# A hybrid decoder layer on eight cores: rotated heads transposed by DMA instead of TensorE, and the retention score matrix and inner product moved later in the unit

**Profiler page.** One profiled execution on the slowest core, in us unless ns is written; L12 is line 12 of the kernel. 1 busy time (PEld: TensorE's weight loads), 2 busy tenths in 40 slices (PEclk: granted clock), 3 DMA queues, 4 the chain that ended last, 5 costly groups with the idle time before them and its releaser, 6 DMA issues.

```text
span 748.3 us, 13815 instructions; the slowest of 8 cores (738.2 to 748.3 us)
## 1 busy us (share of the span) xinstructions
PE 620.6 (83%) x4109; PEld 308.5 (41%) x4180; DVE 551.6 (74%) x1413; ACT 329.3 (44%) x525; POOL 287.4 (38%) x188
## 2 busy tenths in 40 slices
PE   0155764999799999998999889999999999999963
PEld 0022321444344544454445434444444544444431
DVE  1001353778598898899899648987888998899987
ACT  0040214336444664444447435745644654445431
POOL 4001022244254444444456104444444444455442
PEclk9997877999899999999899979999999999999987
DMA  8999996569473333323535676562262223223231
GB/s 167 188 181 175 190 256 156 130 174 147 84 207 78 87 110 92 79 81 97 201 109 142 195 241 185 131 193 78 69 199 79 78 78 78 79 78 99 79 93 56
DMA packets 67225, 97.67 MB, mean 131 GB/s; under 512 B 43808, under 2 KB 49184, under 8 KB 64576
## 3 DMA queue, kind: packets, MB, share of 16 engines
q1 hardware_dynamic: 60352, 81.58, 39.9%
q0 software_dynamic: 6800, 15.21, 13.1%
HBM read 79.99 MB, written 24.38 MB: 139 GB/s over the span
## 4 chain that ended last, share of the span: by engine, by line
PE 51%; DVE 14%; DMA 10%; another core or an unknown queue 10%; issue 7%; ACT 4%; SPq 2%; DVEq 1%; POOLq 0%; ACTq 0%
PE ps L309 26%; PE ps L345 10%; PE ps L326 6%; DMA xt<-wout 3%; DMA mixT<-mixed 2%; PE ps L333 2%; DMA tabt<-tabs 2%; ACT Eb L692 2%; DVE rA L774 2%; DVE sg L789 2%; PE ps L371 2%; DMA srs<-xT_s 1%; DVE Sst L960 1%; DVE rc L811 1%
## 5 line engine op out<-in xcount | busy, mean ns | idle before, releaser
L345 PE MATMUL ps<-wog,mixT 128*128 128x512 bf16 x525 | 127.2, 397 | 17.3 <-DVE gS L976 10.5
L1048 POOL TENSOR_TENSOR qkr<-rA,rB 128x1024 bf16<-128x1024 f32 x33 | 83.2, 2522 | 109.1 <-DVE rB L782 109.1
L1029 POOL TENSOR_TENSOR ot<-ot,lnb_bc 128x1024 f32<-128x1024 f32 x32 | 75.6, 2363 | 95.7 <-ACT ot L666 54.7
L1035 POOL TENSOR_TENSOR scr<-scr,smalls_s 128x1 f32<-128x1 f32 x33 | 45.6, 1383 | 148.9 <-DVE scr L847 146.8
L345 PEld LDWEIGHTS ps<-wog,mixT 128*128 128x128 bf16 x528 | 53.0, 101 | 84.7 <-issue 27.8
L326 PE MATMUL ps<-hT,wsb_q 128*128 128x512 bf16 x242 | 62.5, 406 | 8.9 <-ACT hT L607 7.0
L309 PE MATMUL ps<-wsb_vr,hT 128*128 128x512 bf16 x261 | 64.2, 389 | 5.5 <-DMA wsb_vr<-w_vr 5.1
L309 PE MATMUL ps<-wsb_gr,hT 128*128 128x512 bf16 x261 | 64.1, 390 | 3.9 <-DMA wsb_gr<-w_gr 3.6
L697 ACT ACTIVATE Eb<-ps 128x1024 bf16<-128x1024 f32 x30 | 30.7, 1024 | 76.9 <-PE ps L371 76.9
L309 PE MATMUL ps<-wsb_kr,hT 128*128 128x512 bf16 x250 | 62.9, 394 | 1.9 <-DMA wsb_kr<-w_kr 1.0
L774 DVE TENSOR_TENSOR rA<-ps,tabt 128x1024 f32<-128x1024 f32 x33 | 39.9, 1209 | 31.9 <-PE ps L309 22.8
(11 more groups left out here) (147 smaller groups left out, 1106.5 us busy)
## 6 DMA issues: line engine op xcount, KB each, us to landing
xT_s<-xT SPq DMA_DIRECT2D x8, 2048.0 KB, 9.4
xt<-xp SPq DMA_DIRECT2D x32, 512.0 KB, 4.3
yp<-ot SPq DMA_DIRECT2D x31, 512.0 KB, 3.1
tabt<-tabs SPq DMA_DIRECT2D x33, 128.0 KB, 3.9
wog<-wada POOLq DMA_DIRECT2D x2, 1024.0 KB, 16.7
sld<-wada POOLq DMA_DIRECT2D x2, 1024.0 KB, 43.5
cch<-wada POOLq DMA_DIRECT2D x2, 1024.0 KB, 50.0
sld<-srT SPq DMA_DIRECT2D x8, 256.0 KB, 4.7
```

Of the source, the lines that this page charges most:

```text
L345: ins = e.matmul(bank(2 + nh), mixT[:, kc, :], wog[:, kc, nh * 512:(nh + 1) * 512], start=kc == 0, stop=kc == 7)
L1029: e.tensor_tensor(o, o, lnb_bc[:], ALU.add).then_inc(p_yout, 1)
L1035: e.tensor_tensor(rsl, vpl, smalls[:, 16:17], ALU.pow).then_inc(p_rsl, 1)
L1048: e.tensor_tensor(qkr[:].rearrange("p h d -> p (h d)"), rA[:], rB[:], ALU.add).then_inc(p_qk, 1)
```

**Starting point.**

| what | value |
|---|---|
| time, median of 3 (lowest to highest) | 745.78 us (745.54 to 750.86) |
| profiled execution, its own time | 749.86 us |
| span of its slowest core (all cores 738.2 to 748.3) | 748.3 us |
| mean granted clock of TensorE, the eight cores | 0.950 to 0.959 |
| TensorE busy | 620.6 us (83%) |
| VectorE busy | 551.6 us (74%) |
| ScalarE busy | 329.3 us (44%) |
| GpSimd busy | 287.4 us (38%) |
| chain that ended last | PE 51%, DVE 14%, DMA 10%, another core or an unknown queue 10%, issue 7%, ACT 4% |

**Reference program.**

```python
q_r = _rotary(q_r, pos_p)
k_r = _rotary(k_r, pos_p) * (HEAD_DIM_R ** -0.5)
...
# _retention_chunk, 128 rows at a time, S carried along
s = jnp.einsum('bihd,bjhd->bhij', qf, kf) * dmat[None]
intra = jnp.einsum('bhij,bjhe->bihe', s, vf)
inter = jnp.einsum('bihd,bhde->bihe', qf, Sf) * q_decay[None, :, :, None]
S_new = jnp.exp(log_gamma * L)[None, :, None, None] * Sf + jnp.einsum(
    'bjhd,bjhe->bhde', kf * k_decay[None, :, :, None], vf)
...
mixed = jnp.concatenate([o_a * jax.nn.silu(g_a), o_r * jax.nn.silu(g_r)], axis=-1)
y = mixed @ w_out
x = LayerNorm(alpha * x + gate * y)
```

**Modification.** The transposes of the rotated heads leave TensorE, and their copy leaves ScalarE, for all units but the first; SP issues a DMA transpose from `qkr` to `qkrT` (`turn_heads`) once the heads are added and the inner product of the unit has read the old ones. On TensorE a prompt unit now begins with the attention scores and the state update, then both projections q and k of the next unit, and only then the score matrix and the inner product. VectorE masks the score matrix after the state update and rotates the next unit's heads right behind it; the gating of the output is split in two halves. GpSimd adds the rotated heads ahead of the group's reciprocal root. The hunk left out declares the semaphore `d_qt`.

```diff
--- before.py
+++ after.py
...
@@ -354,8 +354,10 @@
             out_half(1).then_inc(t_y, 1)
 
         def score_matrix(u):
-            e.wait_ge(a_qkrT, at(u))
-            if u > 0:
+            if u == 0:
+                e.wait_ge(a_qkrT, 1)
+            else:
+                e.wait_ge(d_qt, 16 * u)
                 e.wait_ge(v_gc, u)
             for h in range(4):
                 ins = e.matmul(bank(6, h * 128, (h + 1) * 128), qkrT[:, 4 + h, :], qkrT[:, h, :], start=True, stop=True)
@@ -440,6 +442,7 @@
         e.wait_ge(d_c1, 80)
         qk_transposes(0)
         e.wait_ge(d_wi["va"], 16)
+        e.wait_ge(v_rot, 1)
         project(0, 1, "va", t_zva)
 
         for u in range(U + 1):
@@ -447,18 +450,29 @@
             nxt = u + 1 < U
             if live and u != SM:
                 n = UNITS[u][1]
-                score_matrix(u)
+                e.wait_ge(a_T, T_BEFORE[u])
+                if u > 0:
+                    e.wait_ge(v_mixA, u)
+                scores(u, "c", t_Sc)
                 e.wait_ge(p_ks, at(u))
                 e.wait_ge(a_vr, at(u))
-                e.wait_ge(a_T, T_BEFORE[u])
                 for h in range(4):
                     ins = e.matmul(bank(7, h * 128, (h + 1) * 128), ks_b[:, h, :], vr_b[:, h, :], start=True, stop=True)
                 ins.then_inc(t_dS, 1)
-                if u > 0:
-                    e.wait_ge(v_mixA, u)
-                scores(u, "c", t_Sc)
                 if nxt:
+                    if u == 0:
+                        e.wait_ge(a_qkrT, 1)
+                    e.wait_ge(v_rot, at(u))
                     project(u + 1, 0, "qr", None)
+                    e.wait_ge(a_va, at(u))
+                    project(u + 1, 1, "kr", t_zqk)
+                score_matrix(u)
+                if n > 0:
+                    e.wait_ge(a_Ec, prompts(u))
+                    scores(u, "p", t_Sp)
+                if u == 1:
+                    e.wait_ge(v_sg, at(u))
+                    gate_columns()
                 e.wait_ge(v_P, at(u))
                 if n > 0:
                     e.wait_ge(a_Sbf, carried(u - 1))
@@ -467,15 +481,6 @@
                         e.matmul(bank(6, h * 128, (h + 1) * 128), qkrT[:, h, :], Sbf[:, h, :], start=True, stop=False)
                     ins = e.matmul(bank(6, h * 128, (h + 1) * 128), Pr[:, h, :], vr_b[:, h, :], start=n == 0, stop=True)
                 ins.then_inc(t_u, 1)
-                if nxt:
-                    e.wait_ge(a_va, at(u))
-                    project(u + 1, 1, "kr", t_zqk)
-                if n > 0:
-                    e.wait_ge(a_Ec, prompts(u))
-                    scores(u, "p", t_Sp)
-                if u == 1:
-                    e.wait_ge(v_sg, at(u))
-                    gate_columns()
                 if nxt:
                     e.wait_ge(v_S, prompts(u))
                     project(u + 1, 7, "vr", t_zvr)
@@ -495,18 +500,15 @@
                     attend(u, n)
                 if nxt:
                     chunk_in_seven(u, 0)
-                    if u in TSLOT:
-                        qk_transposes(u + 1)
                     if u > 0:
                         e.wait_ge(v_gy0, u)
                     project(u + 1, 2, "ga", None)
-                    if u not in TSLOT:
-                        qk_transposes(u + 1)
                     if u > 0:
                         e.wait_ge(v_gy, u)
                     project(u + 1, 3, "gr", t_zg)
                     chunk_in_four(u)
                     chunk_in_seven(u, 2)
+                    e.wait_ge(v_rot, at(u + 1))
                     project(u + 1, 1, "va", t_zva)
             elif live:
                 score_matrix(u)
@@ -709,7 +712,6 @@
                 if nxt:
                     if todo:
                         evacuate_T(*todo[0], 7)
-                    evacuate_qkrT(u + 1)
                     tanh_gates(u + 1)
                     for index, (g, c) in enumerate(todo[1:]):
                         evacuate_T(g, c, 4 if index == 0 else 7)
@@ -812,7 +813,7 @@
                                              sg[:, u % 2, 512 + h * 128:640 + h * 128], ALU.subtract, ALU.mult)
             ins.then_inc(v_gc, 1)
 
-        def gate_out(u):
+        def gate_out_first(u):
             e.wait_ge(t_y0, at(u))
             if u in (0, SM, SM + 1):
                 if u == 0:
@@ -822,6 +823,8 @@
             if u >= 2:
                 e.wait_ge(d_y[u % 2], 16 * (u // 2))
             e.tensor_tensor(ot[:, u % 2, 0:512], bank(2), gbc[:, 0:512], ALU.mult).then_inc(v_gy0, 1)
+
+        def gate_out_second(u):
             e.wait_ge(t_y, at(u))
             e.tensor_tensor(ot[:, u % 2, 512:1024], bank(3), gbc[:, 512:1024], ALU.mult).then_inc(v_gy, 1)
 
@@ -944,7 +947,8 @@
             nxt = u + 1 < U
             if live and u != SM:
                 n = UNITS[u][1]
-                retention_weights(u)
+                if not nxt:
+                    retention_weights(u)
                 silu_gates(u)
                 e.wait_ge(a_Ec, prompts(u))
                 limit_prompt("c")
@@ -960,12 +964,18 @@
                         ins = e.scalar_tensor_tensor(Sst[:, h, :], Sst[:, h, :], float(GAM[h] ** 128),
                                                      bank(7, h * 128, (h + 1) * 128), ALU.mult, ALU.add)
                     ins.then_inc(v_S, 1)
-                group_stats(u)
-                group_centre(u)
                 if nxt:
+                    retention_weights(u)
                     rotate_cos(u + 1)
                     rotate_sin(u + 1)
-                if n > 0:
+                    if n > 0:
+                        e.wait_ge(a_Ep, with_prev(u))
+                        limit_prompt("p")
+                group_stats(u)
+                if u >= 2 and nxt:
+                    gate_out_first(u - 1)
+                group_centre(u)
+                if not nxt:
                     e.wait_ge(a_Ep, with_prev(u))
                     limit_prompt("p")
                 if u == 1:
@@ -978,10 +988,13 @@
                     e.wait_ge(a_esink, 1)
                 if u == U - 1:
                     attention_finish(u)
-                    gate_out(u - 1)
+                    gate_out_first(u - 1)
+                    gate_out_second(u - 1)
                 else:
+                    if u == 1:
+                        gate_out_first(0)
                     if u > 0:
-                        gate_out(u - 1)
+                        gate_out_second(u - 1)
                     attention_finish(u)
                 if u > 0:
                     residual(u - 1)
@@ -1043,8 +1057,10 @@
         def rotate_add(u):
             e.wait_ge(v_rot, at(u))
             if u > 0:
-                e.wait_ge(t_qkr, u)
+                e.wait_ge(t_qkr, 1)
                 e.wait_ge(p_ks, u)
+                if u > 1:
+                    e.wait_ge(d_qt, 16 * (u - 1))
             e.tensor_tensor(qkr[:].rearrange("p h d -> p (h d)"), rA[:], rB[:], ALU.add).then_inc(p_qk, 1)
 
         def decay_keys(u):
@@ -1090,9 +1106,10 @@
                 if u >= 2:
                     e.wait_ge(v_Ec, prompts(u))
                     affine_bias(u - 2)
+                if nxt:
+                    rotate_add(u + 1)
                 group_rstd(u)
                 if nxt:
-                    rotate_add(u + 1)
                     decay_keys(u + 1)
                 if u > 0:
                     row_rstd(u - 1)
@@ -1157,6 +1174,14 @@
             if u > 0:
                 e.wait_ge(t_y, u)
             e.dma_start(out=mixT[:], in_=mixed[:], transpose=True).then_inc(d_mt, 16)
+
+        def turn_heads(u):
+            e.wait_ge(p_qk, at(u))
+            if u - 1 == SM:
+                e.wait_ge(t_us, 16)
+            else:
+                e.wait_ge(t_u, u)
+            e.dma_start(out=qkrT[:], in_=qkr[:].rearrange("p h d -> p (h d)"), transpose=True).then_inc(d_qt, 16)
 
         def load_state(it):
             if it >= NSL:
@@ -1209,6 +1234,7 @@
             elif u >= 2:
                 store_y(u - 2)
             if live and u != SM and u < U - 1:
+                turn_heads(u + 1)
                 turn_mixed(u)
             if u == SM:
                 load_gate(1)
```

More of the change, by code:

```diff
@@ L270, in sems @@
         return [sem(n) for n in names.split()]
-    d_c0, d_bc, d_c1, d_c2, d_ln, d_xl, d_kc, d_vc, d_out, d_kf, d_vf, d_sp, d_gbc, d_c3, d_mt = sems(
-        "d_c0 d_bc d_c1 d_c2 d_ln d_xl d_kc d_vc d_out d_kf d_vf d_sp d_gbc d_c3 d_mt")
+    d_c0, d_bc, d_c1, d_c2, d_ln, d_xl, d_kc, d_vc, d_out, d_kf, d_vf, d_sp, d_gbc, d_c3, d_mt, d_qt = sems(
+        "d_c0 d_bc d_c1 d_c2 d_ln d_xl d_kc d_vc d_out d_kf d_vf d_sp d_gbc d_c3 d_mt d_qt")
     d_wa = [sem("d_wa%d" % k) for k in range(6)]
```

**Forecast.** TensorE was taken to set the pace, VectorE close behind. From 746 us, 19 came off for the transposes and 9 came back for the new wait: 736 us, range 722 to 753.

**Outcome.** Run time went up by 5.1%.

The changed kernel takes 785.56 us (median of 4, 782.31 to 790.08) against 748.32 us of the kernel before in the same session: a ratio of 1.0511, 95% interval 1.046 to 1.0563. It is slower by 37 us. The forecast was 736 us.

What follows compares the result with a forecast made beforehand.

Steps and rivals of the forecast that it cites:

- The new wait: Before TensorE's inner product: waiting for VectorE's mask product costs some 0.55 us in half of 31 units, 9 us back.
- more when VectorE comes late: Same wait before the inner product: TensorE loses over 0.55 us if VectorE is late; no size given.
- What leaves TensorE: Eight transposes a unit leave TensorE, the pacing engine: 0.61 us, 31 times, at most 19 us saved.
- several us of slack in quiet stages: DMA-turned heads land 3.7 us after issue, rotated early and needed late in the next slot: several us of slack.
- the slower side: Turned heads late from busy DMA, VectorE holding the inner product 1.2 us: 31 x 1.2 = 37 minus 19, about 760; chance 0.20.

**Why the prediction was wrong.**

The main cause is the new order of the unit, not the DMA turn. It puts the score matrix and the inner product behind both projections on TensorE, and the mask product between them behind the state update on VectorE; TensorE then waits 36.6 us for the mask behind the start (from 215 us on), where it waited 12.2 us in the kernel before and 6.8 us with the DMA turn in the old order. By the mean span of the eight cores, 39.0 us were lost: 11.0 with the DMA turn alone, which loses 15.5 us in the crowded start and gains 4.8 us later, and 28.0 more with the order on top of it. The first five units lost 14.6 of the 39.0 us, the units behind them (5 to 32) 24.0.

- **The new wait.** The forecast priced it at 0.55 us in half of 31 units, 9 us. This step failed: the wait grew by 24.4 us. In the half that the forecast counted, units where VectorE is ready in time, it was close: fourteen waits of 0.73 to 0.77 us, 10.3 us together (such a unit became 1.02 us longer in all). For the other half it said "more when VectorE comes late" and put no price on it, because the unit that it had looked at waited 0.76 us already. There VectorE comes late, and the mask now stands in its line behind the gates, the limit of the scores and the state update (1.22, 0.69 and 0.88 us in unit 26), so that TensorE idled 2.22 us in that unit; in the kernel before, the mask came first in the unit. Twelve such waits, of 0.99 to 4.74 us, make 26.3 us, some 14 us more than the kernel before waited in these units. Moving the score matrix up between the projections gave back 8.6 us of span, moving the mask up as well 14.9 us. Of the 28.8 us that the order costs in units 5 to 32, 12.4 us were still there after both moves, and their cause stays open.
- **What leaves TensorE.** The forecast took 0.61 us off each of 31 units, 19 us. With the DMA turn alone, a unit paced by TensorE went from 18.98 to 18.54 us, 0.44 us less, and units 5 to 32 gained 4.8 us (7.3 us with the first five units' heads left on TensorE). The direction was right, the term two and a half to four times too large. One reason is that the 0.61 us of the row is more than such a unit gave back; the other is a wait that the forecast had at nothing: TensorE waited 13.7 us, in 13 places behind the start, for heads still being turned, over 1 us in each of units 30 and 31, which became no shorter. In the new order this wait is gone (0.2 us), but the freed time went into the wait for the mask: the DMA turn took only 3.3 us off units 5 to 32 there.
- **The clock.** The forecast counted idle time at its own length. The time that TensorE spent at half its clock grew from 19.2 to 40.5 us behind the start. With three useless matmuls in each gap it fell to 24.7 us, and units 5 to 32 became 7.4 us shorter, although in the unit looked at (26) the inner product started no earlier.
- **The start.** The forecast expected several us of slack in quiet stages, which held for the changed kernel (turns landed in 3.1 us), and kept the crowded start for the slower side. There the score matrix waited 18.1 us for the heads of unit 1 and 8.7 us for unit 4. Issuing two 960 KB copies later took away the wait for unit 4 and 7.3 us of units 2 to 5, so that wait was the queue ahead of the turn. For unit 1 the queue's part was not tried by itself; in the old order, leaving the heads of units 1 to 5 on TensorE brought the whole start back (112.7 us, 114.1 before).
- **The slower side.** About 760 us was given for it (764 by its own terms), with a chance of 0.2, from late heads in the start and a mask that VectorE holds back, and the runs confirm both. Its 37 us for the wait at the mask are near the 36.6 us of the trace, but in part by luck: it meant 1.2 us more in each of 31 units, and the wait grew by 24.4 us, unevenly. It fell short because it took the full 19 us of savings off, gave the late heads no price and left out the clock.

**What to carry to other kernels.**

A move that frees the pacing engine is worth what it saves only if the work left between a request to another engine and its answer still covers that round trip; count, for each hand-over, what the first engine does until the answer comes, and what the second engine has in line ahead of it. When a transpose goes to a DMA queue, look at what stands ahead of it in that queue in the busiest stage, and let that stage keep the old way: here, in the old order, that turned +1.8% into -1.1%. An idle gap in TensorE can cost more than its length, through the clock.

**What the runs showed of the hardware.**

In unit 26 of the changed kernel a TensorE gap of 2.22 us was followed by 3.4 us at 0.5 of the clock. With the gap cut to 1.29 us by three matmuls that nobody reads, the clock stayed at 1.00 and the unit was 1.7 us shorter. A gap of that size alone doesn't decide it: in the kernel before, every core has one of 3.2 us in unit 13, and the clock fell during it or within 1 us of its end on four of the eight cores, and not on the other four. An issue that stands behind other transfers in its DMA queue can hold the issuing engine: behind two 960 KB copies a store's issue took 6.63 us of SP and a turn's 9.40 us, against 0.34 and 1.24 us with the copies issued later.
